# Sixteen modulation blocks loaded without a ring and folded on three engines, and the latents' norms made beside the query blocks

**Profile.** The page is one execution under the profiler, slowest core; times in us unless marked ns, Lnnn a source line. Parts: engine busy times, 40 slices in busy tenths (PEclk is TensorE's granted clock), DMA queues, the critical chain, the costliest instruction groups (busy, mean ns, idle before and its releaser), DMA issues. The chain is left out here.

```text
span 2486.3 us, 33189 instructions
## 1 busy us (share of the span) xinstructions
PE 2366.3 (95%) x11793; PEld 2023.6 (81%) x11793; DVE 1344.7 (54%) x2443; ACT 783.9 (32%) x1172; POOL 1081.5 (43%) x728
## 2 busy tenths in 40 slices
PE   6998989999999999999959999999998989999999
PEld 5776777888788888888859999999977767788787
DVE  5567544799875222222227888888856553333322
ACT  1343442222333222222213333333332442333211
POOL 0039901445688888886056778884100300000000
PEclk9999989999999999999979999999998999999999
DMA  7213313754577777677537999999821101232322
GB/s 245 68 60 111 112 50 114 264 165 146 142 169 183 148 143 146 146 144 213 196 115 267 366 359 342 346 353 355 320 77 56 43 9 68 76 99 95 97 87 87
DMA packets 177649, 409.05 MB, mean 165 GB/s; under 512 B 55712, under 2 KB 97568, under 8 KB 170528
## 3 DMA queue, kind: packets, MB, share of 16 engines
q1 hardware_dynamic: 115296, 315.53, 38.6%
q0 software_dynamic: 61696, 84.12, 13.2%
q10 hardware_dynamic: 576, 8.39, 0.9%
HBM read 347.00 MB, written 60.95 MB: 164 GB/s over the span
## 5 line engine op out<-in xcount | busy, mean ns | idle before, releaser
L1331 DVE TENSOR_TENSOR p_lo<-p_raw,p_hi 128x1024 fp32r<-128x1024 f32 x230 | 282.3, 1227 | 521.1 <-ACT p_hi L1228 358.3
L58 PE MATMUL ps<-p_h_hi,p_hi 128*128 128x512 f32 x1152 | 452.9, 393 | 3.7 <-POOL p_lo L1078 3.1
L59 PE MATMUL ps<-p_h_lo,p_hi 128*128 128x512 f32 x1152 | 448.5, 389 | 0.0
L60 PE MATMUL ps<-p_h_hi,p_lo 128*128 128x512 f32 x1152 | 448.4, 389 | 0.0
L1104 POOL DMA_INDIRECT gates<-p_tok,p_g_cell x256 | 413.1, 1614 | 79.1 <-issue 79.1
L58 PE MATMUL ps<-p_w_hi,p_hi 128*128 128x384 f32 x1024 | 348.4, 340 | 18.7 <-DVE p_w_lo L1481 16.3
L60 PE MATMUL ps<-p_w_hi,p_lo 128*128 128x384 f32 x1024 | 347.5, 339 | 4.4 <-issue 4.4
L59 PE MATMUL ps<-p_w_lo,p_hi 128*128 128x384 f32 x1024 | 347.4, 339 | 4.3 <-issue 4.3
L1228 ACT ACTIVATE p_hi<-p_raw 128x1024 fp32r<-128x1024 f32 x144 | 152.6, 1060 | 470.9 <-PE ps L60 460.9
L58 PEld LDWEIGHTS ps<-p_h_hi,p_hi 128*128 128x128 f32 x1152 | 216.4, 188 | 49.0 <-issue 2.5
L1248 ACT ACTIVATE p_hi<-p_raw 128x1024 fp32r<-128x1024 f32 x126 | 133.7, 1061 | 379.0 <-PE ps L60 300.3
(11 more groups left out here) (354 smaller groups left out, 3924.8 us busy)
## 6 DMA issues: line engine op xcount, KB each, us to landing
p_raw<-U_d SPq DMA_DIRECT2D x128, 512.0 KB
p_raw<-V_d SPq DMA_DIRECT2D x128, 512.0 KB
a_w_raw<-w_ada_d SPq DMA_DIRECT2D x48, 512.0 KB, 3.6
activations<-p_q SPq DMA_DIRECT2D x128, 192.0 KB
f_raw<-w_gu_d SPq DMA_DIRECT2D x44, 512.0 KB
gates<-p_dense POOLq DMA_DIRECT2D x16, 1024.0 KB, 7.0
p_big<-activations SPq DMA_DIRECT2D x8, 1536.0 KB
p_h_lo<-activations SPq DMA_DIRECT2D x8, 1536.0 KB
```

What stands on the lines that cost most here:

```text
L58: pe.matmul(out, w_hi, x_hi, start=start, stop=False)
L59: pe.matmul(out, w_hi, x_lo, start=False, stop=False)
L60: return pe.matmul(out, w_lo, x_hi, start=False, stop=stop)
L1331: dve.tensor_tensor(lo[:, r % 2, :], raw[:, r, :], hi[:, r % 2, :].bitcast(F32), ALU.subtract).then_inc(lo_ready, 1)
```

**Old kernel.**

| | us |
|---|---|
| median of 3 runs | 2491.77 |
| lowest and highest | 2485.95 to 2505.44 |
| the profiled execution | 2488.44, span 2486.3 |
| busy in the span: TensorE, VectorE, ScalarE, GpSimd | 2366.3, 1344.7, 783.9, 1081.5 |
| mean granted clock of TensorE | 0.976 |

**Task.**

```python
c_act = silu(c)
mod = c_act @ w_ada + b_ada                  # 1024 -> 6 * 1024
sh_a, sc_a, g_a, sh_f, sc_f, g_f = split(mod, 6)
h = rmsnorm(x) * (1 + sc_a) + sh_a
qa, ka, va, q_lat, kv_lat, k_rope = split(h @ w_in)
o_a = windowed_gqa(qa, ka, va, sink)         # 8 query heads, 2 key heads of 64
o_b = latent_attention(rmsnorm(q_lat) * q_norm, rmsnorm(kv_lat) * kv_norm, k_rope)
x = x + g_a * (concat(rmsnorm(o_a), rmsnorm(o_b)) @ w_out)
x = x + g_f * peer(modulate(rmsnorm(x), sh_f, sc_f))   # product-key experts
# then the second block: attention and pooling mixer, SwiGLU
```

**Patch.** The 16 blocks get places of their own in tiles that are still free (queries, keys, values, outputs), and no longer pass through the ring; x is loaded after four of them. Six are multiplied by TensorE as before, five by VectorE, and five by ScalarE (eight scaled copies of 128x128 each); VectorE folds the ten. The sums of x's squares and their inverse stand among the blocks, no longer behind them, and most filler matmuls there go. The latents' sums, inverses, roots, normalised latents and the broadcast of the rotated key move from behind V to the blocks from the rotary key to the last query block, and 60 filler matmuls go. GpSimd starts its blocks after the first modulation is made. The diff, cut:

```diff
-    ADA_RAW = [1, 4, 7, 9, 12, 14]
-    ADA_FOLD = [m for m in range(ADA_A) if m not in ADA_RAW]
+    ADA_RAW = [0, 2, 4, 9, 11, 14]
+    ADA_FOLD = [1, 3, 5, 7, 6, 8, 10, 12, 13, 15]
+    ADA_SCALED = [6, 8, 10, 12, 13]
+    SUMS_BY = 6
     ADA_POOL = list(range(ADA_A, 48))
-    EARLY = 10
-    ada_items = [("raw" if m in ADA_RAW else "folded", w_ada_d[m], SLOT) for m in range(ADA_A)]
-    items = ada_items[:EARLY] + [("split", w_in_d[m], SLOT) for m in range(2)] + ada_items[EARLY:]
-    items += [("split", w_in_d[m], SLOT) for m in range(2, 10)]
+    items = [("split", w_in_d[m], SLOT) for m in range(10)]
...
-        fold = qh[:, 0:2, :].rearrange("p a (k c) -> p (a k) c", c=P)
-        folded = qh[:, 2:5, :].rearrange("p a (k c) -> p (a k) c", c=P)
+        ada_w = [h[:, 2 * i:2 * i + 2, :] for h, n in ((qh, 4), (kh, 4), (v_mla, 2), (q_swa, 2)) for i in range(n)]
+        ada_w += [o_tok[:, i // 2, 2 * (i % 2):2 * (i % 2) + 2, :] for i in range(4)]
+
+        def by_k(block):
+
+            return block.rearrange("p a (k c) -> p (a k) c", c=P)
+
+        fold = by_k(normed.full[:])
+        scaled_w = [product[:], by_k(normed.x[:])]
+        folded = [h[:, c * P:c * P + P] for h in (k_swa[:], v_swa[:].rearrange("p t c -> p (t c)")) for c in range(4)]
+        folded += [partial[:, c, :] for c in range(2)]
         ss = sb("ss", [P, 2 * TT])
 
         def x_square(k):
 
-            return o_tok[:, k // TT, k % TT, :]
+            return norms.sq[:, k, :] if k < 2 else rotation.x[:, k - 2, :] if k < 4 else rotation.t[:, (k - 4) // 2, k % 2, :]
...
+                def ada_load(m):
+                    sp.dma_start(ada_w[m], w_ada_d[m].rearrange("p (a n) -> p a n", a=2)).then_inc(ada_in[m], 16)
+
                 sp.dma_start(cols[:], cols_d).then_inc(cols_in, 16)
-                stream.loads(sp, 0, 2)
-                sp.dma_start(xT[:], xT_d).then_inc(x_loaded, 16)
-                stream.loads(sp, 2, 4)
+                for m in range(2):
+                    ada_load(m)
                 o, w = TABS["ones"]
                 sp.dma_start(ones[:], tabs_d[:, o:o + w]).then_inc(ones_in, 16)
-                stream.loads(sp, 4, ADA_A + 2)
+                for m in range(2, 4):
+                    ada_load(m)
+                sp.dma_start(xT[:], xT_d).then_inc(x_loaded, 16)
+                for m in range(4, 10):
+                    ada_load(m)
+                stream.loads(sp, 0, 2)
+                for m in range(10, ADA_A):
+                    ada_load(m)
+                stream.loads(sp, 2, 4)
                 sp.dma_start(sink[:], sink_d).then_inc(loaded, 16)
                 for name, dst in [("ident", ident)] + list(tab.items()):
                     o, w = TABS[name]
                     sp.dma_start(dst[:], tabs_d[:, o:o + w]).then_inc(loaded, 16)
-                stream.loads(sp, ADA_A + 2)
+                stream.loads(sp, 4)
...
-                pool.wait_ge(silu_done, 1)
+                pool.wait_ge(mod_step, 1)
...
-                    n = stream.raws[ADA_RAW.index(m)]
-                    stream.wait_landed(pe, n)
+                    pe.wait_ge(ada_in[m], 16)
                     for k in range(KD):
-                        mm = pe.matmul(ps[:, 6, m:m + 1], stream.raw[:, n % stream.R, k * P:k * P + P], cact[:, k:k + 1],
+                        mm = pe.matmul(ps[:, 6, m:m + 1], by_k(ada_w[m])[:, k, :], cact[:, k:k + 1],
                                        start=(k == 0), stop=(k == KD - 1))
-                    mm.then_inc(stream.raw_used, 1)
+                    mm.then_inc(raw_done, 1)
+
+                def column(a):
+
+                    pe.wait_ge(fold_ready, a + 1)
+                    m = ADA_FOLD[a]
+                    pe.matmul(ps[:, 6, m:m + 1], folded[a], ones[:, 0:1], start=True, stop=True).then_inc(fold_done, 1)
...
-                for m in ADA_RAW:
-                    ada(m)
+                ada(0)
+                ada(2)
                 pe.wait_ge(ones_in, 16)
+                column(0)
+                column(1)
+                keep_awake(pe, ps[:, 4, :], ones[:], 8)
+                ada(4)
                 for k in range(KD):
                     pe.wait_ge(norms.sq_ready, k + 1)
                     pe.matmul(norms.bank, ones[:], x_square(k), start=k == 0, stop=k == KD - 1).then_inc(norms.summed, 1)
-                for a, m in enumerate(ADA_FOLD):
-                    keep_awake(pe, ps[:, 4, :], ones[:], 2)
-                    pe.wait_ge(fold_ready, a + 1)
-                    pe.matmul(ps[:, 6, m:m + 1], folded[:, a, :], ones[:, 0:1], start=True, stop=True).then_inc(fold_done, 1)
+                column(2)
+                column(3)
+                ada(9)
+                column(4)
+                column(5)
+                ada(11)
+                ada(14)
+                for a in range(6, len(ADA_FOLD)):
+                    column(a)
                 keep_awake(pe, ps[:, 4, :], ones[:], 12)
...
-                    if j == K:
+                    if j == KROPE:
                         norms.sums(pe, ones[:], 1, KD, 2)
-                    if j == Q0 + 2:
-                        norms.sums(pe, ones[:], 2, KD + 2, 1)
                     if KROPE < j:
                         n = j - 1 - KROPE
                         rotation.pe(pe, n, tab["pair_mla" if n == 0 else "pair_swa"][:], kept, j)
-                keep_awake(pe, ps[:, 4, :], ones[:], 60)
+                    if j == Q0:
+                        norms.sums(pe, ones[:], 2, KD + 2, 1)
...
+                def scale(b):
+
+                    m = ADA_SCALED[b]
+                    act.wait_ge(ada_in[m], 16)
+                    if b >= 2:
+                        act.wait_ge(multiplied, b - 1)
+                    for k in range(KD):
+                        ins = act.activation(scaled_w[b % 2][:, k, :], by_k(ada_w[m])[:, k, :], ACT.Copy, scale=cact[:, k:k + 1])
+                    ins.then_inc(prod_ready, 1)
+
+                act.wait_ge(silu_done, 1)
                 act.wait_ge(x_loaded, 16)
                 for k in range(KD):
                     act.activation(x_square(k), xT[:, k, :], ACT.Square).then_inc(norms.sq_ready, 1)
+                scale(0)
+                scale(1)
                 stream.split_hi(act, 0)
                 stream.split_hi(act, 1)
+                scale(2)
                 norms.root(act, 0)
+                scale(3)
+                scale(4)
...
-                    if j == V:
+                    if j == K:
                         norms.root(act, 1)
+                    if j == Q0 + 1:
                         norms.root(act, 2)
+                    if j == Q0 + 2:
                         normed.act(act, KD, latn_hi, 2)
+                    if j == Q0 + 3:
                         normed.act(act, KD + 2, latn_hi[:, 2:3, :], 1)
+                    if j == Q0 + 1:
                         act.wait_ge(rotation.done, 1)
...
-                for a in range(len(ADA_FOLD)):
-                    n = stream.folded[a]
-                    stream.wait_landed(dve, n)
-                    if a:
-                        dve.wait_ge(fold_ready, a)
-                    dve.tensor_tensor(fold, stream.raw[:, n % stream.R, :].rearrange("p (k c) -> p k c", k=KD),
-                                      cact[:].unsqueeze(2).broadcast_to([P, KD, P]), ALU.mult).then_inc(stream.folded_used, 1)
-                    dve.wait_ge(stream.folded_used, a + 1)
-                    dve.tensor_tensor(fold[:, 0:4], fold[:, 0:4], fold[:, 4:8], ALU.add).then_inc(fold_step, 1)
-                    dve.wait_ge(fold_step, 2 * a + 1)
-                    dve.tensor_tensor(fold[:, 0:2], fold[:, 0:2], fold[:, 2:4], ALU.add).then_inc(fold_step, 1)
-                    dve.wait_ge(fold_step, 2 * a + 2)
-                    dve.tensor_tensor(folded[:, a, :], fold[:, 0, :], fold[:, 1, :], ALU.add).then_inc(fold_ready, 1)
-                norms.inverse(dve, 0, KD, D)
-                dve.wait_ge(stream.raw_used, len(ADA_RAW))
+                for a, m in enumerate(ADA_FOLD):
+                    if m in ADA_SCALED:
+                        b = ADA_SCALED.index(m)
+                        block = scaled_w[b % 2]
+                        dve.wait_ge(prod_ready, b + 1)
+                    else:
+                        block = fold
+                        dve.wait_ge(ada_in[m], 16)
+                        if a:
+                            dve.wait_ge(fold_ready, a)
+                        dve.tensor_tensor(block, by_k(ada_w[m]), cact[:].unsqueeze(2).broadcast_to([P, KD, P]), ALU.mult).then_inc(fold_step, 1)
+                        dve.wait_ge(fold_step, 2 * a + 1 + sum(x not in ADA_SCALED for x in ADA_FOLD[:a]))
+                    done = 2 * a + sum(x not in ADA_SCALED for x in ADA_FOLD[:a + 1])
+                    dve.tensor_tensor(block[:, 0:4], block[:, 0:4], block[:, 4:8], ALU.add).then_inc(fold_step, 1)
+                    dve.wait_ge(fold_step, done + 1)
```

(23 more changed lines are left out.)

**Forecast.** The first block's opening was taken as one line, so that what delays the first projection delays the end. Gains of 15 + 3 + 13 = 31 us gave 2461 us, 2448 to 2475 in 8 of 10 cases.

**Outcome.** Run time went down by 1.4%.

| | before | changed |
|---|---|---|
| median of 4 runs each | 2496.42 us | 2462.59 us |
| lowest to highest | 2485.95 to 2505.44 | 2454.22 to 2466.56 |
| the profiled execution, its span | 2488.44, 2486.3 | 2466.56, 2464.8 |
| busy: TensorE, VectorE, ScalarE, GpSimd | 2366.3, 1344.7, 783.9, 1081.5 | 2351.5, 1347.1, 795.7, 1073.8 |
| mean granted clock of TensorE | 0.976 | 0.969 |

The ratio is 0.9861, with a 95% interval of 0.9812 to 0.9911. The changed kernel was run again later, 12 times: ratio 0.9931 (0.9898 to 0.9964), a gain of 17 us (9 to 25). It is faster; how much the experiments must say, since executions of a kernel that ran ten times or more lie 21 to 47 us apart. The ratios are of executions in the faster of two states, and so are not the quotients of the medians.

A forecast was written before the change was run, and what follows sets the result against it.

The forecast's parts named there:

- First term: First block's opening: without the ring's waits, with sums and inverse among the blocks and ScalarE's share, first projection 15 us earlier.
- Second term: ScalarE's 9.15 us wait before the third square held back a weight split; earlier latents' sums return about 3 us of TensorE.
- Third term: Behind the last projection TensorE does only filler for 16 us; latents' norms made beside the query blocks win 13.
- The way to slower: Idle TensorE keeps its lower clock through the projections: up to 72 us more, less the 31, 2533 us; slower by over 1%: 0.04.

**Why the prediction was right in the time, and wrong in the sum.**

**The time.** The forecast was 2461 us (2448 to 2475) by 31 us of gain; the medians were 2462.6 and, in the repeat, 2470.3. The 34 us between the first medians are partly the spread of four runs: the kernel before had a median of 2496 over four, and of 2485 and 2490 over 33 and 23. With 12 runs of the changed kernel the gain was 17 us (9 to 25), and in its two traces attention starts 18.4 and 19.0 us earlier than in that of the kernel before. The later stages keep this (the second modulation, made behind attention, 18.3 us earlier in both). The change itself is worth nearer 18 us than 31; that the first median came so close to 2461 is in part luck.

**The main cause.** The kernel is faster because the first projection starts earlier, at 47.97 instead of 62.06 us, and that is mostly an order of work on TensorE. Before, the sums of x's squares stood behind all its blocks (42.75 to 52.4 us), and then came ten columns with fillers between, to 59; the modulation had to wait for that tail. With the kernel before and only this order changed (sums after the fourth block, the fillers between the columns gone) the first projection came at 52.41 and attention 9.5 us earlier; with all of the modulation half (the 16 blocks changed, the latents' norms as before) attention starts 10.2 us earlier. These are starts in one trace each: by its time the order alone is not told from no change (ratio 0.9976, 0.9948 to 1.0005).

**First term, 15 us for the modulation half: about right in size (14.1; 12.7 in the repeat) and in its steps, but it did not say which of three moves carried it.** The forecast named the ring's end, the sums among the blocks and ScalarE's share together, and saw the last fold near 43 us, the modulation at 44, the first projection at 47. They came at 43.42, 44.17 and 47.97. The blocks landed earlier (TensorE's last by 33.08 instead of 39.31 us), but the last fold gained only 0.4 us on the kernel before (43.78): the inverse (4 us) now stood ahead of it on VectorE, GpSimd's weight splits slowed two of VectorE's adds by 4.1 us, and ScalarE stood 4.20 us waiting for an inverse with two blocks still to scale. With the order alone the last fold ended at 45.20 and the inverse (0.68 + 3.35 us) ran behind it. The other 4.4 us are thus the inverse among the folds (3.2), the fold that ended earlier than in that trace (1.8), less 0.5 for fillers ahead of the first projection. Whether VectorE had room for the inverse without ScalarE's share was not tried; in the kernel before it stood idle 3.25 us at a stretch waiting for a block. The forecast also took a low clock into the 15, and the clock was low: the 12 fillers ahead of the first projection took 4.29 us, 5.47 in the repeat, and held it back by 1.0 and 2.0 us.

**Second term, 3 us for the earlier latents' sums: about right in the first trace.** ScalarE's wait before the third square fell from 9.15 to 3.71 us, and the way from the first projection to the end of the last query block from 60.6 to 58.2 us. In the repeat it took 60.0: the clock there fell to 0.86 and 0.80 from 60 to 70 us.

**Third term, 13 of the 16 us behind V: this step failed.** It said that VectorE has room, and that two inverses and the broadcast delay "some splits", 3 us. From the end of the query blocks to the first up-projection the kernel before took 27.75 us, the changed one 24.51, and 20.14 in the repeat: 3.2 and 7.6 us won. The delay falls in one place. ScalarE works in order: it waited 7.93 us for the kv latent's inverse, made the broadcast (3.62 us), and only then the copy and the split that V needs. TensorE came to V 4.2 us late, and in the first trace its clock fell to the lower of its two levels (0.50) right after, so that V took 19.3 us instead of 11. With the broadcast moved beside V the wait was gone, V took 11.1 us at full clock and attention started 3.9 us earlier still. It was no more because the next wait stands close: the kv latent, late behind the same queues, is ready only at 125.4 to 129.5 us, and where V ran at full clock with no filler ahead of it TensorE waited 3.9 to 4.1 us for it. So the 16 us of idle behind V were not removed but mostly moved: ahead of V, into V, or behind it. With the latents' norms moved alone attention started 3.7 us earlier.

The terms close for the first trace: 14.1 + 2.4 + 3.2 is 19.7, and the way from the first up-projection to attention took 1.3 us longer (30.8 against 29.4), which leaves 18.4. In the repeat they are 12.7 + 0.6 + 7.6, less 1.9, which is 19.0.

**The way to slower, half clock through all the projections, did not come**, but the clock did fall ahead of them. In all five traces with the modulation half it was 0.50 from 35 to 40 us, where the kernel before had 1.00; in the first trace of the changed kernel it was back at 1.00 from 47 us, in the repeat from 50, with TensorE in fillers without a gap from 44 us on. From 50 to 110 us it was then 1.00, and 0.97 in the repeat. It fell again on V, and not in every execution: in the repeat V ran at full clock behind the same wait. The Trainium skill, "TensorE: Matmul & The Clock Gate", section "What's actually happening", says that how many matmuls of one kernel run at the lower clock varies from run to run; these two traces of one kernel agree (19.3 and 10.7 us for V). The clock fell on V in two of the three traces with an idle wait ahead of V, and in none of the five where TensorE had no wait there or filler in it: the fall goes with the wait, but the wait does not make it certain. In the repeat, and with the broadcast moved, the lower level came behind the wait for the kv latent instead: 0.50 from 130 to 135 us, and from 125 to 130 us.

**What stays open.** Whether moving the broadcast pays in the measured time: its ratio (0.9906) and that of the changed kernel on another chip (0.9931) have intervals that overlap, and its second modulation came 1.2 us later than the changed kernel's. How much of the order's gain is the sums and how much the fillers. And why attention falls to half clock for 10 to 60 us, differently in each execution, was not tried.

**What to carry to other kernels.**

Before crediting faster loads or another engine, ask what stands behind the last of that work in each engine's order: here moving one group of sums ahead of the last blocks, and dropping fillers, brought the first projection 9.7 us earlier, most of the 14.1 of a change of loads, buffers and engines. Work moved into a stage that seems to have room is to be followed on each in-order engine to the next thing that another engine waits for there: an inverse and 3.6 us of broadcast that ScalarE does ahead of a copy and a split left 3 to 8 us of the 13 that were forecast. The same held at the start: a root ahead of two blocks made VectorE wait for both. And when executions of one kernel differ by more than the gain, compare the start of a later stage in several traces, beside the medians.

**What the runs showed of the hardware that was not expected.**

A wait of about 4 us, broken by one short group of matmuls, was followed by half clock for the 19 us of matmuls behind it in two traces of three. These matmuls left TensorE hardly idle: in the changed kernel's first trace the granted clock stayed 0.50 from 115 to 130 us with TensorE busy throughout.

Beside GpSimd's work VectorE's instructions got much longer. In the repeat of the changed kernel one of 128x512 took 2.21 us instead of 0.49 where a GpSimd product ran. In all five traces with the modulation half two adds took 2.46 and 2.32 us (2.31 to 2.33) instead of 0.42 and 0.29 beside GpSimd's splits of weights. The Trainium skill, "GPSIMD Engine Reference", section "8. Key points", says that the two share their SBUF interfaces; these rows agree, at 4.5 times for the first instruction.

Attention, the same 814 rows of matmuls each time, took from 145.5 us (with the order alone changed, at a mean clock of 0.99) to 164.9 us (with the modulation half alone, at 0.81). In every trace but that longest one GpSimd was busy for 18 of every 20 us of its first 100 us.
